# Gate branch ahead of keys and attention in the first mixer, and all sample-state updates beside the last feed-forward

**Trace summary.** One profiled execution on the slowest core, in us unless ns is written; L12 is line 12 of the kernel. 1 busy time (PEld: TensorE's weight loads), 2 busy tenths in 40 slices (PEclk: granted clock), 3 DMA queues, 4 the chain that ended last, 5 costly groups with the idle time before them and its releaser, 6 DMA issues.

```text
span 1622.4 us, 34514 instructions; the slowest of 8 cores (1614.7 to 1622.4 us)
## 1 busy us (share of the span) xinstructions
PE 1577.0 (97%) x11831; PEld 973.2 (60%) x11831; DVE 967.9 (60%) x2103; ACT 659.7 (41%) x1484; POOL 420.5 (26%) x744
## 2 busy tenths in 40 slices
PE   6889999999999999999999999999999999999998
PEld 3444445766666766566565666675664577675443
DVE  6765645765556876664545655466655577765533
ACT  3834324544326653252322523364443375443400
POOL 5352122112222223341312312222213221222110
PEclk9999999999999999999999999999999999999999
DMA  9777799978959989979699798889586577566951
GB/s 198 161 116 128 144 166 189 165 118 145 182 113 200 177 158 189 168 198 232 199 200 211 149 198 173 203 162 203 139 182 143 167 207 190 174 180 229 284 210 75
DMA packets 79866, 284.91 MB, mean 176 GB/s; under 512 B 9056, under 2 KB 10752, under 8 KB 79664
## 3 DMA queue, kind: packets, MB, share of 16 engines
q0 software_dynamic: 56112, 202.92, 65.3%
q1 hardware_dynamic: 17152, 61.90, 11.5%
q10 hardware_dynamic: 6432, 17.88, 2.9%
HBM read 373.84 MB, written 50.36 MB: 261 GB/s over the span
## 4 chain that ended last, share of the span: by engine, by line
PE 91%; DMA 2%; issue 2%; POOL 2%; DVE 2%; ACT 1%; SPq 0%; ACTq 0%; DVEq 0%; POOLq 0%
PE bank L681 46%; PE bank L669 30%; PE bank L908 6%; DMA X<-xin 2%; PE bank L646 2%; POOL st L1846 1%; PE bank L747 1%; DMA wt<-wall 1%; PE bank L981 1%; PE bank L757 1%; PE bank L906 1%; PE bank L675 0%; PE bank L961 0%; PE bank L888 0%; PE bank L927 0%
## 5 line engine op out<-in xcount | busy, mean ns | idle before, releaser
L681 PE MATMUL bank<-hT,wt 128*128 128x320 bf16 (+3 forms) x5184 | 822.7, 314 | 1.9 <-ACT p L1167 0.6
L681 PEld LDWEIGHTS bank<-hT,wt 128*128 128x128 bf16 x5184 | 497.3, 98 | 266.1 <-issue 9.6
L669 PE MATMUL bank<-wt,af 128*128 128x512 bf16 x1452 | 328.2, 380 | 1.5 <-DVE af L1544 0.9
L1928 POOL DMA_DIRECT2D wt<-wall x269 | 154.4, 576 | 550.2 <-PE bank L681 330.0
L1184 ACT ACTIVATE ft<-bank 128x320 f32<-128x320 f32 (+3 forms) x264 | 122.4, 465 | 373.9 <-PE bank L681 365.0
L1532 DVE SCALAR_TENSOR_TENSOR ft<-ft,bank 128x320 f32<-128x320 f32 (+3 forms) x264 | 137.1, 521 | 190.5 <-ACT ft L1184 189.6
L669 PEld LDWEIGHTS bank<-wt,af 128*128 128x128 bf16 x1452 | 139.7, 98 | 160.0 <-issue 5.3
L1544 DVE TENSOR_TENSOR af<-ft,bank 128x320 bf16<-128x320 f32 (+3 forms) x264 | 137.6, 522 | 59.0 <-PE bank L681 40.8
L1526 DVE SCALAR_TENSOR_TENSOR X<-bank,X 128x512 f32<-128x512 f32 (+1 forms) x140 | 92.9, 665 | 132.6 <-PE bank L669 132.2
L1926 POOL DMA_DIRECT2D wt<-wsc x124 | 70.0, 566 | 268.5 <-PE bank L681 162.2
L1846 POOL TENSOR_TENSOR st<-st,mhalf 128x1 f32<-128x1 f32 (+5 forms) x153 | 130.1, 850 | 22.8 <-DVE qkd L1794 0.2
(11 more groups left out here) (207 smaller groups left out, 1442.8 us busy)
## 6 DMA issues: line engine op xcount, KB each, us to landing
wt<-wall POOLq DMA_DIRECT2D x249, 512.0 KB, 10.3
wt<-wsc POOLq DMA_DIRECT2D x112, 512.0 KB, 6.8
wsc<-wt SPq DMA_DIRECT2D x52, 512.0 KB, 9.7
X<-sin SPq DMA_DIRECT2D x32, 512.0 KB, 8.4
X<-xin SPq DMA_DIRECT2D x18, 512.0 KB, 10.4
y<-X ACTq DMA_DIRECT2D x16, 512.0 KB, 10.1
sts<-X ACTq DMA_DIRECT2D x16, 512.0 KB, 6.0
wt<-wall POOLq DMA_DIRECT2D x20, 384.0 KB, 9.0
```

Source lines behind the costliest of these rows:

```text
L669: i = self.e.matmul(out, lhsT=src(k)[:, st.sl(blk)], rhs=wsel(k), start=(k == 0), stop=(k == nk - 1))
L681: i = self.e.matmul(out, lhsT=w.ap[:, w0 + k * 128:w0 + k * 128 + 128], rhs=h[:, k, lo:lo + n], start=(k == 0), stop=(k == 7))
L1928: self.e.dma_start(out=b.ap[:, 0:cols], in_=K.wall[K.WIDX[name]][:, 0:cols]).then_inc(*self.land(b, "w", name, si))
```

**Old kernel.**

| what | before |
|---|---|
| time, median of 3 | 1624.31 us |
| profiled execution: its own time / span of the slowest core | 1623.95 / 1622.4 us |
| TensorE matmul busy | 1577.0 us (97%) |
| VectorE, ScalarE, GpSimd busy | 967.9, 659.7, 420.5 us |
| matmul busy in 0 to 20, 20 to 40, 40 to 80, 80 to 120 us | 4.1, 19.7, 34.3, 35.9 us |
| ScalarE busy in 0 to 20, 20 to 40, 40 to 80, 80 to 120 us | 8.4, 7.0, 33.5, 13.9 us |
| matmul busy in 1300 to 1340, 1340 to 1380 us (40 us each) | 38.4, 39.4 us |
| DMA share and GB/s, 1380 to 1420 and 1420 to 1460 us | 0.53 at 173, 0.63 at 178 |
| last store of a sample state issued | by 1545.5 us |

**Computes.**

```python
for l in range(DEPTH):                       # DEPTH = 2
    if l % 2 == 0:                           # first mixer: attention (A) and gMLP gate branch (B)
        z = _rms(x, norm_mix[l]) @ w_in_ab[j]            # -> q | k | v | u | v-gate
        a = windowed_attention(rms(q), rms(k), v, rel_bias, sink)
        b = gelu(u) * (W_s @ layernorm(gelu(zv)) + b_s)  # W_s causal, 128 x 128 per group
        x = x + concat([a, b]) @ w_out_ab[j]
    else:                                    # second mixer: recurrence over a matrix state per head
        # S_t = diag(f_t) S_{t-1} + (1 - f_t) i_t^T ; o_t = S_t^T q_t
        x = x + (_rms(o, out_norm) * sigmoid(gt)) @ w_out_c[j]
    x = x + (silu(h @ w_gate[l]) * (h @ w_up[l])) @ w_down[l]     # h = RMSNorm(x), D_FF = 2816
```

**Change tried.** The first mixer issues the gate branch (`g`, then `u`) ahead of keys, queries and attention, in all four stages; the fetches of the first weights follow the same order, and two set-up loads wait for other events. The updates of heads 0 to 3 are no longer steps of the last recurrence (stage D); all eight heads are updated in phase 8.

```diff
 def load_tb(self, kb):
-        self.wait_ge(*self.at("w", "u1", 0))
+        self.wait_ge(*self.at("w", "kv", 0))
 def load_ws(self):
-        self.wait_ge(*self.at("w", "u0", 0))
+        self.wait_ge(*self.at("X", 1))
 def first_fetches(st):
         return dict(
-            kv=[("kv", b) for b in st.allb], q0=[("q", b) for b in st.body], q1=[("q", b) for b in st.body],
+            g0=[("g", b) for b in st.body], g1=[("g", b) for b in st.body],
             u0=..., u1=...,
-            g0=[("g", b) for b in st.body], g1=[("g", b) for b in st.body])
+            kv=[("kv", b) for b in st.allb], q0=[("q", b) for b in st.body], q1=[("q", b) for b in st.body])
 def l0(st):
         norm(st, st.allb, 0)
-        for blk in st.allb:
-            qk(st, blk)
+        for blk in st.body:
+            gate_v(st, blk)
         for ti, (lo, n) in enumerate(tiles(0, st.width)):
             for c in range(4):
                 P.step("pe", Tensor.u, st, ti, lo, n, c)
                 P.step("act", Scalar.ug, st, ti, lo, n, c)
+        for blk in st.allb:
+            qk(st, blk)
         for blk in st.body:
-            gate_v(st, blk)
             if blk != SB:
                 attn(st, blk)
         out_proj(st, 0)
 def l1(st):
-            if st.i == 3:
-                update_s(p, ("f", 3, 2 * p, 0))
         out_proj(st, 1)
 # plan
-        fetch(..., after=("X", 1) if x == "kv" else None)
+        fetch(..., after=("X", 1) if x == "g0" else None)
     P.at(8, 0)
-    for h in range(4, 8):
+    for h in range(8):
         update_s(h, first_pe(8, 1))
```

More of the change, by code:

```diff
@@ L2363, in plan @@
             ends = ends + first_fetches(B)[x]
-        fetch(x, A, ends, prio=-2.5 + 0.02 * i if i < 3 else -0.06 + 0.03 * i, after=("X", 1) if x == "kv" else None)
+        fetch(x, A, ends, prio=-2.5 + 0.02 * i if i < 3 else -0.06 + 0.03 * i, after=("X", 1) if x == "g0" else None)
     P.at(0, 1)
```

**Effect.** Run time stayed within half a per cent, up by 0.32%.

The changed kernel took 1629.78 us (median of 13 runs) against 1624.7 us of the kernel before (13 runs): a ratio of 1.0032 with a 95% interval of 1.0022 to 1.0043, so it is slower by about 5 us. Ratios leave out the executions in which the cores of one die ran at a lower granted clock, medians do not (without them the changed kernel's median is 1628.5 us). The profiled execution's slowest core has a span of 1626.6 us against 1622.4 us. By their pages, matmuls are busy for 1576.6 us against 1577.0 us: the work is the same, the idle time grew.

A forecast was written before the change was run, and what follows sets the result against it. The prediction took TensorE's matmuls as the bound, 1577.0 of 1622.4 us busy, so only idle time could change. Its terms, 1.3 + 1 - 3.8 - 1.5 + 1.5, gave about minus 1.5 us: 1623 us, range 1612 to 1636.

The forecast's parts named there:

- no change: Whole kernel: a time within 0.3% of the kernel before, about minus 1.5 us forecast; chance 0.43.
- the end: Last feed-forward: 8.4 MB more traffic, about 30 us at 282 GB/s, fits into the slack; plus 1.5 us of waits.
- strongest way to slower: Whole last feed-forward: state traffic starves the weight stream, TensorE waits 8 to 10 us, giving 1633 us; slower had chance 0.24.
- The last recurrence without the state updates: Last recurrence: loses state traffic and small matmuls; 2.2 us idle in 80 us, at most minus 2 us, summed as 1.5.
- The start: First projection: needs two weights, spatial weights load beside them, so it begins near 22 us, not 20.76: plus 1.3 us.
- Attention without filler: Attention, 40 to 80 us: loses four gate projections of 1.9 us as TensorE filler; plus 1 us net.
- The wait of a spatial mix of stage B: Stage B: a spatial mix's 3.85 us wait goes, as that branch is now early; minus 3.8 us.

The follow-up runs named there:

- the eight heads alone: Kernel before, with all eight heads' state updates beside the last feed-forward and the first mixer as before: 1629.07 us, ratio 1.0004.
- the changed kernel's second profile: The changed kernel run once more, unmodified, beside the experiments and compared with the kernel before: 1631.97 us, ratio 1.0026.

**Why the prediction was wrong.**

It forecast no change, 1623 us, with 1612 to 1636 us as its range. The time, 1629.8 us, lies in that range, but the kernel became slower by 0.32% (0.22 to 0.43), about 5 us, where about minus 1.5 us had been summed. The 5 us are just outside of what it called no change. The cause is that in the last feed-forward the transfers of eight heads' states, instead of four, delay the loads of its weights until matmuls wait for them.

- **The main cause, and the step that failed: the end.** The prediction let the additional 8.4 MB of sample states fit into the slack of the DMA engines behind the 40 us in which they are at a share of 0.97, at a cost of 1.5 us of waits for weights. It had named starved weights as its strongest way to slower, with 8 to 10 us of waits, and had given slower a chance of 0.24. Measured, the DMA share is 0.96 to 0.97 for 80 us instead of 40. A weight load issued in the first 40 of them takes 31.3 us to land (median) instead of 17.2, one issued in the 60 us behind them 18.9 us instead of 3.6, and the stretch of the last feed-forward grows from 115.2 to 121.7 us in the mean of the cores. What shows the cause: with the transfers of the four moved heads cut to an eighth, and every engine's work left as it was, the stretch was 116.8 to 116.9 us on all cores and the kernel took 0.9974 of the time before; with the engines' work on them cut to an eighth and the bytes left, it took 1.0026, exactly what the changed kernel itself took on that chip. So the mis-sized term is the wait for weights. In the two profiled executions of the changed kernel matmuls wait 3.1 us for weights in the mean of the cores, none on some and 7.2 and 10.6 us on the worst, not 1.5 us; with the lower clock and the other waits that go with it, it makes the stretch 4 to 5 us longer in the mean (121.7 or 120.8 less 116.8), and 12.7 us on one core (129.5 less 116.8).
- **Why slack that is there did not help.** Loads and stores of states are issued as early as buffers allow, so they run together with the loads of the next weights rather than behind them. On the slowest core of the changed kernel, the last weight of the second half of the first down-projection was issued at 1520.2 us. The matmuls could have used it at 1547.4 us, 27.2 us later; it took 30.7 us to land, and they started at 1551.1 us. With the 17.2 us that such a load took before (23.9 us at most) there would have been no wait. Whatever is free after 1580 us (share 0.45) comes too late for it. By the Trainium skill, page "DMA: Bandwidth & Descriptors", section "Queues, rings and completion order", each of the 16 DMA engines takes turns between the queues that have work, a packet at a time, so a full state queue takes its turns from the weights; the landing times here agree with that (17.2 to 31.3 us for one size of transfer).
- **Eight cores, one time.** The prediction summed one core. The wait for weights is not the same on all of them: in the executions of the changed kernel on the chip of the experiments the fastest core took 1614.6 us in the mean, 1.6 us less than before, the mean core 1.3 us more, and the slowest 1629.8 us, 4.4 us more. The metric is the slowest.
- **The last recurrence without the state updates, at most minus 2 us, summed as 1.5.** About right in idle time: the waits of 1.6 and 0.4 us there are gone. The moved matmuls, 3.2 us, also left, and 2.6 us of matmuls came back in the last feed-forward; the prediction had no term for either.
- **The start, plus 1.3 us.** Wrong in size: the first projection starts 3.6 us later, at 24.3 us. A small matmul on the spatial weights stands in front of it and waits 3.07 us for them; their load, put at about 1.5 us, took 12.7 us from issue to landing. And the second weight that the gate projection needs, expected to land near 20.5 us, landed at 23.3 us, so most of the delay would be there without that matmul.
- **Attention without filler, plus 1 us.** Wrong in sign: idle time in 40 to 80 us fell from 5.8 to 4.0 us in the mean of the cores.
- **The wait of a spatial mix of stage B, minus 3.8 us.** Right: it is gone. By the view of waits, idle time from 30 to 670 us fell from 13.8 to 8.8 us in the mean of the cores, and with the later start counted in, stage A's prompt stores are issued 3.4 us earlier, where the terms of the start added to 1.5 us.
- **What the prediction did not look at: the same order in stages C and D.** Idle time from 670 to 880 us rose from 0.8 to 3.2 us in the mean of the cores. Later, near 895 us, comes a wait for a float32 weight, 3.6 to 5.5 us on every core and absent before; idle time from 880 to 920 us rose from 3.0 to 5.4 us. With the new order alone, the updates of the states left where they were, the wait was there as well and the kernel took 0.9999 of the time before: its gain at the start is spent here.

What stays open: the new order alone (0.9999, 0.9988 to 1.0011) and the eight heads alone (1.0004, 0.9991 to 1.0017) add to 1.0003, while both together measured 1.0026 (1.0014 to 1.0038) on the same chip. That surplus is hardly larger than the three intervals allow. The stretch of the last feed-forward was 118.9 us with the heads alone and 120.8 us with both, in one profiled execution of each, which would put the surplus into the crowded stretch; whether and why the new order makes it more sensitive was not tried. Loads and stores of the states were made lighter together, so which of the two delays the weights more is not known either.

**What to carry to other kernels.**

When traffic is moved beside work that streams its weights, compare how long one weight takes to land with how far ahead it is issued: here a landing time of 17 us cost nothing and one of 31 us cost waits, as the load was issued 27 us ahead. An average of bytes over the whole stretch hides that. An order that helps the first stage has to be checked in the later ones, which have other neighbours. And where the slowest of several cores counts, random waits are paid at their worst, not at their mean.

**What was not expected of the hardware.**

- Much the same DMA share went with quite different rates: 0.97 with 282 GB/s before, 0.96 with 305 and 0.97 with 286 GB/s after, and 1.00 with 336 GB/s on one core of the changed kernel's second profile. The Trainium skill, page "HBM Reference", section "Specifications (TRN2)", gives an effective 358 GB/s for a core. All eight cores stream here, and the highest rate seen over 40 us of the last feed-forward, 345 GB/s (1510 to 1550 us on one core, with all eight heads alone), stays below that; single slices of 2.5 us read up to 416 GB/s.
- A core that waits long for weights can also lose clock. With all eight heads alone, in 1540 to 1580 us, the core that had waited 8.2 us had a mean granted clock of 0.91 of 2.4 GHz, the one with 4.4 us 0.96, and the other six, with at most 1.5 us, 1.00. On the core that waited 10.6 us in the changed kernel's second profile the same window also has 0.91, and the two halves of its down-projection took 10.96 and 11.27 us, 22.2 us together, where a core with a clock of 1.00 took 19.15 us for both: about 3 us of clock. Its stretch is 12.7 us longer than that of such a core: 10.6 us of waits for weights, less 1.4 us by which another wait is shorter, and 3 us of clock make 12.2 us. The link is loose: in the changed kernel's first profile a core that waited 3.5 us for weights has 0.91 in that window, and one that waited 7.2 us has 0.96. The kernel before has 0.96 on its slowest core there, after only 1.4 us of idle time; its down-projection took 20.84 us, and its stretch 115.7 us, where the two cores whose clock stayed at 1.00 had 114.0 us.
